# A two-layer hybrid trunk on one core: first weight quarters split between the rows' parts, two unread products, and one low part moved within the attention loop

### What does this kernel compute?

```python
D_MODEL, SEQ, DEPTH = 1024, 256, 2
for l in range(DEPTH):
    h = rms_norm(x, ln1_g[l])
    proj = h @ w_in[l]                       # 1024 x (6*512 + 8 + 2*1024)
    qa, ka, va, qf, kf, vf, fz, gz = jnp.split(proj, split_points, axis=-1)
    # 4 differential heads (two maps each) and 8 forgetting heads, causal softmax
    ...
    ya = merge_heads(oa) @ w_diff_out[l]
    yf = merge_heads(of) @ w_fox_out[l]
    gates = jax.nn.sigmoid(gz)
    x = x + (gates[..., :dm] * ya + gates[..., dm:] * yf) @ w_o[l]
    h2 = rms_norm(x, ln2_g[l])
    # top-1 of 4 groups, top-2 of its 8 SwiGLU experts
    x = x + hierarchical_moe(h2, ...)
```

### What does the change do?

In layer 0 the first two quarters of chunk 0 are split between the parts of the rows (after banks 0 and 1, and after bank 2), on ScalarE and on VectorE, in place of after all of them. Behind the first transposes of layer 0 TensorE does two products whose result nobody reads. In both layers the low part of chunk 7's second half moves from the end of attention step 2 to its head.

```diff
-LO_STEP.update({9: (9, 0, 2), 10: (9, 2, 2), 1: (7, 0, 2), 2: (7, 2, 2), 17: (11, 0, 2), 18: (11, 2, 2)})
+LO_STEP.update({9: (9, 0, 2), 10: (9, 2, 2), 1: (7, 0, 2), 17: (11, 0, 2), 18: (11, 2, 2)})
...
                 for b in range(4):
+                    if l == 0 and b >= 2:
+                        split_hi(0, b - 2, 1)
                     act.wait_ge(hT_psum, l * 8 + b + 1)
...
-                for q in range(2 if l else 0, QUARTERS):
+                for q in range(2, QUARTERS):
                     split_hi(0, q, 1)
...
                 for b in range(4):
                     if l:
                         split_lo(0, b, 1)
+                    elif b >= 2:
+                        split_lo(0, b - 2, 1)
                     dve.wait_ge(h_hi_ready, l * 4 + b + 1)
...
                 if l == 0:
-                    for q in range(QUARTERS):
+                    for q in range(2, QUARTERS):
                         split_lo(0, q, 1)
...
                 for s in range(MAPS + 3):
+                    if s == 2:
+                        split_lo(7, 2, 2)
                     if s < MAPS:
...
                         if c % 2:
                             last.then_inc(hT_psum, 1)
+                    if l == 0:
+                        for _ in range(2):
+                            group(ps[:, 4, 0:3 * P], [(ident[:, :], mask[:, :])])
```

### What did one profiled run look like?

The page is one execution under the profiler, slowest core; times in us unless marked ns, Lnnn a source line. Parts: engine busy times, 40 slices in busy tenths (PEclk is TensorE's granted clock), DMA queues, the critical chain, the costliest instruction groups (busy, mean ns, idle before and its releaser), DMA issues.

```text
span 1333.6 us, 18124 instructions
## 1 busy us (share of the span) xinstructions
PE 1272.1 (95%) x7801; PEld 741.5 (56%) x7801; DVE 503.0 (38%) x1020; ACT 314.7 (24%) x510; POOL 73.7 (6%) x59
## 2 busy tenths in 40 slices
PE   7999998999999999999989999989999999999997
PEld 5788996444444344444368899854444444444342
DVE  6978774122112211112189687642211221112111
ACT  5545542101010100100164556310101010100011
POOL 1410003000000000000024000120000000000000
PEclk9999999999999999999999999999999999999999
DMA  8543559999999999999954335799999999999996
GB/s 258 210 161 126 191 195 401 429 427 427 428 426 428 427 428 428 427 428 425 412 181 178 140 115 190 269 430 428 425 430 425 428 427 428 427 428 427 428 422 262
DMA packets 67015, 465.64 MB, mean 349 GB/s; under 512 B 11090, under 2 KB 12148, under 8 KB 39284
## 3 DMA queue, kind: packets, MB, share of 16 engines
q1 hardware_dynamic: 66000, 464.15, 84.3%
q10 hardware_dynamic: 932, 0.28, 0.1%
HBM read 463.37 MB, written 1.05 MB: 348 GB/s over the span
## 4 chain that ended last, share of the span: by engine, by line
PE 74%; DMA 17%; DVE 5%; DVEq 2%; issue 1%; ACT 1%; POOL 1%; SPq 0%; ACTq 0%
PE ps L1626 38%; PE ps L1333 8%; PE ps L1346 6%; DMA ring<-in_w_exp_up_dram 6%; PE ps L1348 6%; PE ps L1347 6%; DMA vq<-in_w_exp_gate_dram 5%; DMA ring<-in_w_exp_gate_dram 5%; PE ps L1723 4%; PE ps L1696 2%; DMA ring<-in_w_in_dram 1%; DVE ring_split L832 1%; PE ps L1683 1%; POOL rstd L545 1%; DVEq L979 1%
## 5 line engine op out<-in xcount | busy, mean ns | idle before, releaser
L1626 PE MATMUL ps<-ring,qkd 128*64 128x512 f32 x1216 | 346.8, 600 | 10.2 <-DMA vq<-in_w_exp_gate_dram 4.4
L1626 PEld LDWEIGHTS ps<-ring,qkd 128*64 128x64 f32 x1216 | 110.0, 138 | 156.1 <-issue 155.8
L1346 PE MATMUL ps<-ring_split 128*128 128x256 f32 (+1 forms) x448 | 152.6, 341 | 11.8 <-DVE ring_split L832 9.8
L1626 PE MATMUL ps<-ring,qkT 128*64 128x512 f32 x512 | 155.8, 595 | 0.0
L1347 PE MATMUL ps<-ring_split 128*128 128x256 f32 (+1 forms) x448 | 147.9, 330 | 0.0
L1348 PE MATMUL ps<-ring_split 128*128 128x256 f32 (+1 forms) x448 | 147.8, 330 | 0.0
L832 DVE TENSOR_TENSOR ring_split<-ring,ring_split 128x2048 fp32r<-128x2048 f32 (+1 forms) x64 | 128.0, 2021 | 6.0 <-ACT ring_split L611 5.8
L1221 DVE SCALAR_TENSOR_TENSOR qkT_split<-ps,slot_gate,qkd_split 128x512 fp32r<-128x512 f32 x64 | 48.0, 751 | 206.2 <-ACT qkd_split L744 206.2
L1187 DVE TENSOR_TENSOR pick<-slot_no,place 128x128 bf16<-128x128 f32 x64 | 15.8, 288 | 255.3 <-PE ps L1333 255.1
L1203 DVE SCALAR_TENSOR_TENSOR qkT<-ps,slot_rstd,qkT 128x512 f32<-128x512 f32 x32 | 36.1, 1129 | 191.6 <-PE ps L1626 191.6
L611 ACT ACTIVATE ring_split<-ring 128x2048 fp32r<-128x2048 f32 (+1 forms) x64 | 106.5, 1697 | 5.3 <-DMA ring<-in_w_in_dram 5.3
(11 more groups left out here) (272 smaller groups left out, 1803.7 us busy)
## 6 DMA issues: line engine op xcount, KB each, us to landing
ring<-in_w_exp_down_dram SPq DMA_DIRECT2D x40, 2048.0 KB, 31.4
ring<-in_w_exp_gate_dram SPq DMA_DIRECT2D x38, 2048.0 KB, 26.1
ring<-in_w_exp_up_dram SPq DMA_DIRECT2D x38, 2048.0 KB, 32.4
ring<-in_w_in_dram SPq DMA_DIRECT2D x19, 2048.0 KB, 7.9
qkT<-in_w_exp_gate_dram SPq DMA_DIRECT2D x8, 2048.0 KB, 27.5
vq<-in_w_exp_up_dram SPq DMA_DIRECT2D x8, 2048.0 KB, 24.7
gT<-in_w_exp_up_dram SPq DMA_DIRECT2D x6, 2048.0 KB, 21.9
xr_hT<-in_w_exp_up_dram SPq DMA_DIRECT2D x6, 2048.0 KB, 26.4
```

Source lines behind the costliest of these rows:

```text
L1346: mm(out_ap, a_hi, b_hi, start=(i == 0), stop=False)
L1626: last = mm(ps[half, bank, :], a[:, half], b[e], start=(i == 0), stop=(i == len(parts) - 1))
```

### How long did it take before?

| | before |
|---|---|
| median of 3 runs | 1340.77 us |
| the profiled execution's own time | 1335.3 us |
| its span in the profile | 1333.6 us |
| mean granted TensorE clock | 0.989 of full speed |
| TensorE matmul (PE) busy | 1272.1 us, 95% |
| VectorE (DVE) busy | 503.0 us, 38% |
| ScalarE (ACT) busy | 314.7 us, 24% |
| GpSimd (POOL) busy | 73.7 us, 6% |
| data moved | 465.64 MB, mean 349 GB/s |

### What happened to the run time?

The edit hardly moved the run time (-0.32%).

The changed kernel took 1335.80 us, the median of 16 runs (1334.08 to 1336.76), against 1339.89 us for 16 runs of the kernel before (1336.94 to 1342.32): a ratio of 0.9968, with a 95% interval of 0.9961 to 0.9975. That is 4.1 us, or 0.3%: faster, inside the 0.5% that the prediction called the same, and over twice the 1.6 us that it forecast.

What follows compares the result with a forecast made beforehand. Around both edits VectorE with its feeders was taken to set the pace. Layer 0's start counted 0 and the attention move 2 x 0.8 = 1.6 us, off 1340.8 us: 1339.2 us, range 1335 to 1342.5.

Steps and rivals of the forecast that it cites:

- the 0.5% that the prediction called the same: Whole kernel: a time within 0.5% of the kernel before, given a chance of 0.90.
- Layer 0's start: Layer 0: first projection ends some 2 us earlier, but on no path to the end, so this term is 0.
- The move of the low part: Attention, each layer: step 2's softmax comes 1.36 us later, step 4's product starts earlier, 0.8 us gained.
- The sum, 2 x 0.8 us: Attention of both layers: 0.8 us gained in each, 1.6 us or 0.1% in all, carried into the expert stage.
- The strongest way to a slower kernel: Attention, both layers: step 2's delay of 1.36 us is passed on whole and not won back, giving 1343.5 us.

Runs made afterwards that it cites:

- the first three experiments: Against the kernel before: chunk 7's second low part moved alone, 0.9966; layer 0's start changed alone, 1.0002; the two unread products alone, 1.0002.

### Why was the prediction right in direction and small in size?

**Layer 0's start is worth nothing.** The prediction held that splitting the first quarters between the rows' parts, with two unread products in the first wait, makes the first projection end some 2 us earlier but lies on no path to the end. That held. With this part alone the kernel took 1340.63 us against 1340.65 us, a ratio of 1.0002 (0.9991 to 1.0013). In its trace the first product started at 11.78 us and not at 13.61 us, and the second projection's at 24.52 us and not at 26.20 us. TensorE then waited 1.64 us for the split of chunk 3 (2.04 us in the changed kernel), and chunk 4's first product came at 63.68 us against 63.72 us before, so nothing was left of the lead: VectorE sets the pace there, behind a transfer that the change does not move.

**The move of the low part gains 0.8 us per layer by the order of work.** The prediction held that step 2's softmax comes 1.36 us later and that TensorE starts step 4's product behind step 2's scaled gate and no longer behind the low part. The softmax came 1.39 us later, counted from step 0's (11.05 us behind it, and 9.66 us before), and step 4's first product 0.14 us behind the end of that gate. The gain was 0.76 us in layer 0 and 0.77 us in layer 1: step 0's softmax to step 4's takes 18.44 and 18.43 us in the changed kernel and 19.20 us in both layers before. VectorE's idle 1.10 us before step 2's softmax shrank to a wait of 0.27 us for the high part, 0.10 us more than the prediction's own times give (101.26 us, less the 101.09 us at which VectorE came free). Nothing was lost behind it: the move alone took 1335.68 us against 1340.65 us, a ratio of 0.9966 (0.9950 to 0.9981), which is the whole gain of the change (0.9968).

**The sum, 2 x 0.8 us, is the step that was too small; 4.1 us were measured.** It counted the idle time that TensorE loses before step 4 and left out what follows it in many executions. Behind the wait of 1.98 us the granted clock could fall to its lower level, 1.2 GHz, for 3.4 us of step 4's product, and that cost 1.48 us in a layer. The main cause of the measured gain is that the move shortens this wait to 1.31 us, and with it the half-clock stretch is gone. Two measurements show it. Three profiles have the attention as it was, with the wait of 1.98 to 1.99 us: the kernel before, the kernel with only the earlier split and the unread products at layer 0's start, and the kernel with only those unread products. The stretch is in three of their six layers (none, two and one). In the three profiles with a wait of 1.31 us or less (the changed kernel, the move alone, and the kernel before with that wait filled), it is in none of six layers. And with nothing changed but two unread products, put into that wait so that 1.12 us of it were left, the kernel before got 3.3 us faster (0.9975, interval 0.9965 to 0.9985), while VectorE's work stood where it was. The clock's 3.3 us and the order's 1.5 us sum to 4.8 us; the whole change measured 4.1 us (3.4 to 5.2 by its interval). Two stretches of 1.48 us make at most 3.0 us, within the interval of the filled wait (2.0 to 4.7 us). How often each layer has one was not counted execution by execution: at the three layers in six of the profiles the clock would be worth 1.5 us a run and the whole 3.0 us, under the interval of the change. So either most executions have the stretch in both layers, or a part of the gain lies in another place; no run shows which.

**What in the profile could have told it.** The profiled execution of before had taken 1335.3 us, 5.5 us below the median of 1340.77 us that stood beside it. It was an execution with the full clock in step 4 of both layers, so its rows priced the change as worth 1.5 us, rightly for executions like it. That is not all of its luck. The execution with only layer 0's start changed had a span 5.2 us longer; 2 x 1.48 us of that lie in step 4, and 2.0 us between the two attention loops, which no edit touches. There its granted clock was 0.63 from 215 to 224 us where that of before was 1.00; no run tests what this alone costs. In the runs of before made beside the first three experiments, the five shortest (1335.9 to 1337.8 us) had a mean granted clock of 0.988 to 0.991, and the other 18 (1340.1 to 1343.3 us) one of 0.981 to 0.988. With the move alone, seven runs lay within 1334.3 and 1337.1 us, all at 0.990 to 0.993.

The Trainium skill (TensorE: Matmul & The Clock Gate, Part 1) says of the slow products at a kernel's start that their number is "run-variable". The traces show a like variation in the middle of a kernel: one and the same wait of 1.98 to 1.99 us was followed by the full clock in three layers and by the half clock in three.

The strongest way to a slower kernel, that step 2's delay is passed on whole, did not come about: step 2's softmax came 1.39 us later, and step 3's 0.83 us earlier all the same, both counted from step 0's.

### What carries over to other kernels?

Before a change is priced from one trace, the trace's own time is to be set beside the median: where it lies well below, the trace is a lucky one, and what is missing from it is a candidate for the gain. A short wait of TensorE ahead of dense products on the path can be worth more than its length, as the products behind it may run at the lower clock (here up to 1.48 us a layer beside the 0.77 us of the order); the wait can be shortened by moving work of another engine into that engine's own idle time, or filled with products that nobody reads. Work that ends earlier in front of another engine's pace brought nothing here, and made a new wait.

### What did the runs show of the hardware that was not expected?

The clock did not fall during the wait but behind it: in the run with only layer 0's start changed the first products of step 4 after 1.99 us of idle time followed each other at the full rate, and those at the half clock began 0.46 us after the restart (108.16 against 107.70 us) and went on for 3.4 us. The same happened behind the new wait at layer 0's start in the changed kernel: 2.04 us idle up to 51.72 us, products every 0.43 us from 52.52 us on, and a granted clock of 0.86 over the stretch from 50 to 62 us (1.00 before), as the windows view shows:

```profile
50.00:62.00 12.00, 10.28 (x38) 8.35 (x39) 11.38 (x24) 4.70 (x4) 4.52 (x2) 0.86 0.48 176
```

Waits of 1.12 and 1.31 us before step 4 were followed by the full clock in all six layers seen, and so was one of 1.64 us at layer 0's start in the run of that part alone.
